# Ten rooms for gathered rows and two slots of split weights in an eight-core decoder kernel

## The chip, the cores and the metric

One Trainium2 chip, 8 cores, one program on all of them. Core i returns the output of tokens 64i to 64i + 63; the first two layers are computed by every core for all 512 tokens. The metric is the device time of the slowest core in microseconds.

## The reference

A decoder trunk of two residual layers over 512 tokens of width 1024, in float32: an attention mixer (forgetting attention and native sparse attention), an expert layer, a recurrent mixer, a second expert layer, and a last RMSNorm. The change is in the first expert layer, which for every token and each of 8 heads picks the best 16 of 16384 one-neuron experts by a product of two sets of 128 keys:

```python
def block(args):
    xb, idb, gb = args
    act = gelu(einsum('btd,bthkd->bthk', xb, u_tab[idb]), approximate=False)
    w = (gb * act).astype(v_tab.dtype)
    return einsum('bthk,bthkd->btd', w, v_tab[idb])
```

idb are the picked experts (8 x 16 = 128 for a token), gb their softmax gates, u_tab and v_tab the tables of 16384 rows of 1024 floats.

## The kernel before

The first expert layer (`peer`) treats the 512 tokens in two ways. The first 128 tokens (one tile, one token in each partition) are *gathered*: for each of 128 picks, a DMA fetches row ids[token, pick] of u_tab, 128 rows of 4 KB, 512 KB, into a room of a ring in SBUF, DVE forms the dot product; after gelu and gate, the rows of v_tab are fetched into rooms of the same ring and DVE adds them, weighted, to an accumulator. That makes 256 rows (called a row below: 512 KB), in an order of batches of 16 (`Gather`). The ring has 9 rooms; row n goes to room n % SLOTS, and POOL issues it once DVE has used row n - SLOTS. The other 384 tokens are *dense*: all 128 x 128 experts are computed by matmuls of u and v, and weighted by a gate matrix that is zero where an expert was not picked.

Float32 precision comes from splitting: each operand of a matmul is a high part (rounded on ACT) and a low part (the difference, on DVE or POOL), and three products are summed.

Three blocks follow each other, with a barrier between them. `peer_pick` finds the picks, and computes the first 46 of the 128 dense activations. `peer_gates` (the *gate stage*) builds the gate matrix and computes 28 more. `peer_dense` (the *dense stage*) computes the last 54 and multiplies all with v.

**Gate stage, `peer_gates`.** 384 tokens in 48 batches of 8. For a batch b, DVE makes four masks (E, I, B1, B2, lines 1977 to 1981) in one of TURNS = 3 slots, PE multiplies them, 16 matmuls into two PSUM banks (L2028, L2029), and ACT copies the banks to a stage buffer (L2064). Four batches fill a stage of 2 MB, which SP stores to HBM (L2101); there are two stage buffers. Between batches the 28 activations are computed: for weight n, SP loads u (a pair of weights, 1 MB, two slots; L2079), ACT rounds it to u_hi (L2042), DVE makes u_lo (`split_u`, L1970), PE runs 24 matmuls (`U(n)`, L2013 to L2015), ACT applies gelu (L2048) and SP stores the pair. u_hi and u_lo have US slots each. The order of each engine is written out by hand:

- PE runs U(n) behind batch at(n) = n * 46 // 24, for n below 24: behind batches 0, 1, 3, 5, ..., 21, 23, 24, 26, ..., 44. The last four follow batch 47.
- DVE waits, for batch b from 3 on, until PE has summed batch b - 3. It splits weight b in the first US batches, and weight n + US in batch at(n) + LOW, LOW = 6, behind the masks of that batch. Every second batch it uses one gathered row (24 in this stage).
- ACT rounds weight n + US behind the gelu of weight n, which stands behind the copies of batch at(n) + 1.
- SP loads the pair of n + 6 in step at(n) + 3 of its own order, and waits there until both weights whose slot the pair takes are split; the stage's store comes behind it in the same step or later.

**Dense stage, `peer_dense`.** 128 steps s; from step 72 on PE also computes U(s + 2). PE multiplies with v (L2214 to L2216, 18 matmuls of 512 columns), ACT and POOL split v (L2240, L2279), DVE weighs (L2311) and splits (L2317) the activations. DVE uses the remaining 232 rows: one a step in steps 4 to 73, then 162 in 50 steps. POOL issues a row when it is no further than SLOTS rows ahead of the first row of the step.

Of the kernel before, what the change touches and what calls it, by code (L numbers as in the profile page):

```python
# [13 lines left out]
P = 128  # L14
# [4 lines left out]
D = 1024  # L19
# [1901 lines left out]
def peer_gates(c, name, hi, lo, A, acts, picks, gates, iota, Gm, G, rows_used, a, acts_stored):  # L1921
# [14 lines left out]
    PAIRS = BATCH // 2  # L1936
    QUADS = TD // PER
    PER_STAGE = STAGE // PER
    US = 3
    EVERY = BATCHES // rows_used  # L1940

    AFTER = 4
# [7 lines left out]
    with ExitStack() as st:  # L1950
        def sb(n, shape, dt=F32):
            return st.enter_context(nc.sbuf_tensor(f"{name}_{n}", shape, dt))
# [3 lines left out]
        u = sb("u", [P, 2, 2, KD, P])  # L1956
        u_hi, u_lo = sb("u_hi", [P, US, KD, P], F32R), sb("u_lo", [P, US, KD, P], F32R)
        u_loaded, stored = ([c.sem(f"{name}_{s}{i}") for i in range(2)] for s in ("u_loaded", "stored"))
# [4 lines left out]
        def columns(x, b):  # L1963
            return bc(x[:, b * BATCH:(b + 1) * BATCH].rearrange("p (t o) -> p t o", o=2).unsqueeze(2), shape)

        @block.vector
        def _(dve):
            def split_u(n):
                dve.wait_ge(S["u_hi"], n + 1)
                dve.tensor_tensor(u_lo[:, n % US], u[:, n // 2 % 2, n % 2], u_hi[:, n % US].bitcast(F32),  # L1970
                                  ALU.subtract).then_inc(S["u_lo"], 1)

            for b in range(BATCHES):
# [7 lines left out]
                dve.tensor_tensor(B2[:, r], E[:, r], columns(gates[1], b), ALU.mult).then_inc(S["made"], 1)  # L1981
                if b < US:
                    split_u(b)
                n = stage_after.get(b - LOW)
                if n is not None and n + US < GATE_AHEAD:
                    split_u(n + US)
                if b % EVERY == EVERY - 1 and b // EVERY < rows_used:
                    G.use(dve, b // EVERY)
            for n in range(max(n for b, n in stage_after.items() if b + LOW < BATCHES) + US + 1, GATE_AHEAD):
                split_u(n)  # L1990
# [350 lines left out]
def peer(c, A):  # L2341

    nc, name = c.nc, "peer0"
    Gm = nc.dram_tensor("gate_matrix", (P, NK // ROWS, STAGES, ROWS, STAGE), F32).ap()
    acts = nc.dram_tensor("acts_ahead", (AHEAD // 2, P, 2, TD), F32).ap()
    ROWS_USED = 24
    with ExitStack() as st:
        def sb(n, shape, dt=F32):
            return st.enter_context(nc.sbuf_tensor(f"{name}_{n}", shape, dt))
        hi, lo = sb("hn_hi", [P, KD, SEQ], F32R), sb("hn_lo", [P, KD, SEQ], F32R)  # L2350
        rows = sb("rows", [P, NG, D])
        ids, row_gates = sb("ids", [P, NG * PH * TOPK], U32), sb("row_gates", [P, NG * PH * TOPK])
        acts_stored = [c.sem(f"{name}_acts_stored{i}") for i in range(3)]
        picks, gates = ([sb(f"{n}{i}", [P, TD], F16) for i in range(2)] for n in ("picks", "gates"))
        iota = sb("iota", [P, NK, 2], F16)
        with ExitStack() as st3:
            W = PickInputs(c, name, st3, A)
            norm_block(c, f"{name}_norm", A["ffn_norm_g0"], hi, lo, W.first_loads, rows)
            peer_pick(c, f"{name}_pick", hi, lo, W, acts, acts_stored, picks, gates, iota, ids, row_gates)
        ring = sb("gather_ring", [P, 9, D])  # L2360
        acc = [[sb(f"gather_acc{t}_{i}", [P, D]) for i in range(2)] for t in range(NG)]
        dots, gather_act, gather_w = (sb(f"gather_{n}", [P, NG * PH * TOPK]) for n in ("dots", "act", "w"))
        G = Gather(c, f"{name}_gather", PH * TOPK, A["peer_u0"], A["peer_v0"], rows, ids, row_gates, c.h,
                   [ring[:, i, :] for i in range(ring.shape[1])], acc, dots, gather_act, gather_w)

        gate_acts = sb("gate_acts", [P, 2, 2, TD])
        gate_acts_stored = [c.sem(f"{name}_gate_acts_stored{i}") for i in range(2)]
        peer_gates(c, f"{name}_gate", hi, lo, A, acts, picks, gates, iota, Gm, G, ROWS_USED, gate_acts,
                   gate_acts_stored)
        peer_dense(c, f"{name}_dense", hi, lo, A, Gm, acts, G, ROWS_USED, gate_acts, gate_acts_stored)  # L2370
# [416 lines left out]
def build(nc, A, out):  # L2787
    with ExitStack() as ctx:
        c = Core(nc, ctx, A)
        c.make_recurrent(ctx)  # L2790
        constants(c, A)
        even_layer(c, A)
        c.end_layer()
        peer(c, A)
        c.end_layer()
        c.make_own(ctx)
        odd_layer(c, A, out)
        c.end_layer()
# [39 lines left out]
```

## Time and profile before

| | us |
|---|---|
| median of 3 runs | 2258.15 |
| lowest and highest | 2247.14, 2369.91 |
| own time of the profiled execution | 2251.17 |
| its span, slowest core (core 1) | 2249.5 |
| spans of the 8 cores | 2214.4 to 2249.5 |
| mean granted TensorE clock, core 1 | 0.908 of 2.4 GHz |

The profile is of one execution and its slowest core. PE is TensorE's matmuls, DVE VectorE, ACT ScalarE, POOL GpSimd and SP the engine that issues most DMAs. A window's granted clock is 1.00 at 2.4 GHz and 0.50 at 1.2 GHz; a DMA share is the mean busy share of the core's 16 DMA engines.

### The profile page before, as it was taken

The page shows a single profiled execution, that of the slowest core. Times are in us where ns is not written, and L with a number is a line of the kernel's source. Part 1 is how long each engine was busy: PE and PEld are TensorE (multiplying, and loading weights), DVE is VectorE, ACT ScalarE, POOL GpSimd, SP SyncE. Part 2 cuts the span into 40 slices and gives each one's busy share as a digit, 9 for nine tenths or more (in the row PEclk, how much of TensorE's full clock was granted, in tenths as well). Part 3 has the DMA queues.
Part 4 walks back from the last instruction along what each step waited for, and adds up shares of the span by engine and source line. Part 5 has one row for each costly group of instructions (what it writes and reads, how often), then busy time and mean ns, then how long its engine had stood idle before and what let it go on. Part 6 is the DMA issues. An engine that isn't in the chain of part 4 may idle for free. (4 is left out here: it accounts for less than half of the span.)

```text
span 2249.5 us, 25740 instructions; the slowest of 8 cores (2214.4 to 2249.5 us)
## 1 busy us (share of the span) xinstructions
PE 1803.4 (80%) x9053; PEld 1498.0 (67%) x9053; DVE 1637.1 (73%) x2857; ACT 760.9 (34%) x1258; POOL 1175.8 (52%) x764
## 2 busy tenths in 40 slices
PE   5897998889999888969999989999999979781000
PEld 4685555679999777867777779888888866540000
DVE  3533555527999598928989979898988865858778
ACT  4143555333333343522333333333333336630000
POOL 2433533244545411037778767777877725516861
PEclk9897999999999999979999999999999989895555
DMA  6331001254434599989899998999999917549996
GB/s 110 69 70 35 1 1 27 70 158 133 137 105 128 178 289 270 278 262 316 299 313 312 310 300 282 329 323 325 323 330 327 319 45 213 149 155 326 322 321 207
DMA packets 253183, 476.10 MB, mean 212 GB/s; under 512 B 33344, under 2 KB 152640, under 8 KB 253056
## 3 DMA queue, kind: packets, MB, share of 16 engines
q1 hardware_dynamic: 197616, 272.58, 40.1%
q0 software_dynamic: 55440, 201.88, 27.7%
q8 instruction: 73, 1.20, 0.2%
q14 instruction: 54, 0.44, 0.1%
HBM read 432.34 MB, written 42.07 MB: 211 GB/s over the span
## 5 line engine op out<-in xcount | busy, mean ns | idle before, releaser
L2279 POOL TENSOR_TENSOR peer_dense_v_lo<-peer_dense_v,peer_dense_v_hi 128x1024 fp32r<-128x1024 f32 x128 | 335.1, 2618 | 265.0 <-ACT peer_dense_v_hi L2240 263.7
L2214 PE MATMUL bank<-peer_dense_v_hi,peer_dense_w_hi 128*128 128x512 f32 x768 | 312.5, 407 | 65.8 <-DVE peer_dense_w_lo L2317 60.9
L2215 PE MATMUL bank<-peer_dense_v_lo,peer_dense_w_hi 128*128 128x512 f32 x768 | 304.9, 397 | 0.0
L2216 PE MATMUL bank<-peer_dense_v_hi,peer_dense_w_lo 128*128 128x512 f32 x768 | 304.5, 397 | 0.0
L2317 DVE TENSOR_TENSOR peer_dense_w_lo<-peer_dense_w,peer_dense_w_hi 128x384 fp32r<-128x384 f32 x128 | 229.9, 1796 | 57.9 <-ACT peer_dense_w_hi L2246 56.3
L2240 ACT ACTIVATE peer_dense_v_hi<-peer_dense_v 128x1024 fp32r<-128x1024 f32 x128 | 135.8, 1061 | 321.1 <-PE bank L2216 249.3
L2214 PEld LDWEIGHTS bank<-peer_dense_v_hi,peer_dense_w_hi 128*128 128x128 f32 x768 | 146.9, 191 | 125.4 <-issue 90.0
L1434 POOL DMA_INDIRECT peer_gather_ring<-in_peer_u,peer_ids x128 | 150.2, 1174 | 131.6 <-DVE peer_gather_dots L1455 95.2
L1467 DVE SCALAR_TENSOR_TENSOR peer_gather_acc<-peer_gather_ring,peer_gather_w,peer_gather_acc 128x1024 f32<-128x1024 f32 x126 | 195.4, 1576 | 25.4 <-DMA peer_gather_ring<-in_peer_v,peer_ids 20.9
L1455 DVE CUSTOM_DVE_ANT_0 peer_gather_ring<-peer_gather_ring,peer_rows 128x1024 f32<-128x1024 f32 x128 | 179.8, 1418 | 29.1 <-DMA peer_gather_ring<-in_peer_u,peer_ids 28.6
L1638 PE MATMUL bank<-peer_hn_hi,peer_pick_w_hi 128*128 128x384 f32 (+1 forms) x496 | 176.1, 355 | 11.3 <-POOL peer_pick_w_lo L1744 7.0
L1434 POOL DMA_INDIRECT peer_gather_ring<-in_peer_v,peer_ids x128 | 161.3, 1260 | 26.7 <-issue 21.5
L1639 PE MATMUL bank<-peer_hn_lo,peer_pick_w_hi 128*128 128x384 f32 (+1 forms) x496 | 174.7, 352 | 0.0
L1640 PE MATMUL bank<-peer_hn_hi,peer_pick_w_lo 128*128 128x384 f32 (+1 forms) x496 | 174.5, 352 | 0.0
L2216 PEld LDWEIGHTS bank<-peer_dense_v_hi,peer_dense_w_lo 128*128 128x128 f32 x768 | 147.4, 192 | 32.6
L1744 POOL TENSOR_TENSOR peer_pick_w_lo<-peer_u,peer_pick_w_hi 128x1024 fp32r<-128x1024 f32 x46 | 113.1, 2463 | 104.8 <-ACT peer_pick_w_hi L1687 104.8
L2215 PEld LDWEIGHTS bank<-peer_dense_v_lo,peer_dense_w_hi 128*128 128x128 f32 x768 | 147.4, 192 | 27.8
L2203 PE MATMUL bank<-peer_hn_hi,peer_dense_u_lo 128*128 128x384 f32 x432 | 145.1, 336 | 0.0
L2201 PE MATMUL bank<-peer_hn_hi,peer_dense_u_hi 128*128 128x384 f32 x432 | 144.9, 335 | 0.0
L2202 PE MATMUL bank<-peer_hn_lo,peer_dense_u_hi 128*128 128x384 f32 x432 | 144.7, 335 | 0.0
L2246 ACT ACTIVATE peer_dense_w_hi<-peer_dense_w 128x384 fp32r<-128x384 f32 x128 | 66.0, 515 | 216.5 <-DVE peer_dense_w L2311 207.3
L1638 PEld LDWEIGHTS bank<-peer_hn_hi,peer_pick_w_hi 128*128 128x128 f32 x496 | 94.3, 190 | 17.0 <-issue 7.2
(464 smaller groups left out, 4422.9 us busy)
## 6 DMA issues: line engine op xcount, KB each, us to landing
peer_dense_v<-in_peer_v SPq DMA_DIRECT2D x64, 1024.0 KB
peer_dense_u<-in_peer_uT SPq DMA_DIRECT2D x27, 1024.0 KB
gate_matrix<-peer_gate_stage SPq DMA_DIRECT2D x12, 2048.0 KB, 19.7
peer_dense_g<-gate_matrix SPq DMA_DIRECT2D x32, 768.0 KB
peer_u<-in_peer_uT SPq DMA_DIRECT2D x23, 1024.0 KB, 6.3
peer_gate_u<-in_peer_uT SPq DMA_DIRECT2D x14, 1024.0 KB
even_w_in<-in_even_w_in SPq DMA_DIRECT2D x22, 512.0 KB, 5.1
lru_w_in<-in_odd_w_in SPq DMA_DIRECT2D x20, 512.0 KB, 6.0
```

What stands on the lines that cost most here:

```text
L1434: pool.indirect_dma_start(self.ring[n % self.SLOTS], None, self.u_tab if side == "u" else self.v_tab, bass.IndirectOffsetOnAxis(ap=self.id ...
L1455: dve.tensor_tensor_reduce(row, row, self.rows[:, k // self.picks, :], 1.0, 0.0, ALU.mult, ALU.add, self.dots[:, k:k + 1]) \
L1467: dve.scalar_tensor_tensor(acc[:], row, w, acc[:], ALU.mult, ALU.add).then_inc(self.used, 1)
L1638: pe.matmul(o, wh, hi[:, k, tokens], start=(k == 0), stop=False)
L1639: pe.matmul(o, wh, lo[:, k, tokens], start=False, stop=False)
L1640: last = pe.matmul(o, wl, hi[:, k, tokens], start=False, stop=(k == KD - 1))
L2203: last = pe.matmul(o, ul, hi[:, k, tokens], start=False, stop=(k == KD - 1))
L2214: pe.matmul(o[:], wh, vh, start=(x == 0), stop=False)
L2215: pe.matmul(o[:], wh, vl, start=False, stop=False)
L2216: last = pe.matmul(o[:], wl, vh, start=False, stop=(x == NK - 1))
L2279: pool.tensor_tensor(v_lo[:, x % 2], v[:, x // 2 % 2, x % 2], v_hi[:, x % 2].bitcast(F32), ALU.subtract).then_inc(S["v_lo"], 1)
L2317: dve.tensor_tensor(w_lo[:, x % 2], w[:, x % 2], w_hi[:, x % 2].bitcast(F32), ALU.subtract).then_inc(S["w_lo"], 1)
```

## The change

The ring of gathered rows has ten rooms instead of nine, and US, the number of slots of u_hi and of u_lo in the gate stage, is 2 instead of 3. A room is 4 KB a partition, and so is a slot of u_hi or u_lo. LOW, at(n), TURNS and the order of the instructions in the text are as before; where US stands in an index or a count, the index moves with it.

```diff
--- before.py
+++ after.py
@@ -1936,7 +1936,7 @@
     PAIRS = BATCH // 2
     QUADS = TD // PER
     PER_STAGE = STAGE // PER
-    US = 3
+    US = 2
     EVERY = BATCHES // rows_used
 
     AFTER = 4
@@ -2357,7 +2357,7 @@
             W = PickInputs(c, name, st3, A)
             norm_block(c, f"{name}_norm", A["ffn_norm_g0"], hi, lo, W.first_loads, rows)
             peer_pick(c, f"{name}_pick", hi, lo, W, acts, acts_stored, picks, gates, iota, ids, row_gates)
-        ring = sb("gather_ring", [P, 9, D])
+        ring = sb("gather_ring", [P, 10, D])
         acc = [[sb(f"gather_acc{t}_{i}", [P, D]) for i in range(2)] for t in range(NG)]
         dots, gather_act, gather_w = (sb(f"gather_{n}", [P, NG * PH * TOPK]) for n in ("dots", "act", "w"))
         G = Gather(c, f"{name}_gather", PH * TOPK, A["peer_u0"], A["peer_v0"], rows, ids, row_gates, c.h,
```

## Rows read from the trace of the kernel before

**Rows 1.** Table by stage, core 1; columns in its first line, times in us.

```profile
core 1: us, PE busy (x) PEld busy (x) DVE busy (x) ACT busy (x) POOL busy (x), PEclk, DMA share, GB/s
...
765.00:978.00 213.00, 177.51 (x1440) 170.69 (x1440) 176.00 (x269) 87.48 (x152) 26.84 (x24) 0.92 1.01 271
978.00:1828.00 850.00, 784.72 (x3598) 660.82 (x3599) 718.37 (x659) 268.90 (x373) 619.81 (x360) 0.98 0.92 303
```

**Rows 2.** Groups of instructions, gate stage (columns as on the page).

```profile
L2064 ACT ACTIVATE peer_gate_stage<-bank 128x512 f32<-128x512 f32 x96 | 50.4, 602 | 82.7 <-DMA gate_matrix<-peer_gate_stage 73.9 <-PE bank L2029 8.8
...
L1970 DVE TENSOR_TENSOR peer_gate_u_lo<-peer_gate_u,peer_gate_u_hi 128x1024 fp32r<-128x1024 f32 x28 | 34.1, 1222 | 17.4 <-ACT peer_gate_u_hi L2042 17.4
L1977 DVE TENSOR_TENSOR peer_gate_E<-peer_iota,peer_picks 128x1024 f16<-128x1024 f16 x48 | 33.1, 689 | 9.3 <-PE bank L2029 8.7 <-PEq L1550 0.6
```

**Rows 3.** Timeline of DVE, then ACT, gate stage: start, length, engine, line [idle before].

```profile
780.15 0.68 DVE L1977 TENSOR_TENSOR peer_gate_E<-peer_iota,peer_picks 128x1024 f16<-128x1024 f16 x1
...
915.32 0.68 DVE L1977 TENSOR_TENSOR peer_gate_E<-peer_iota,peer_picks 128x1024 f16<-128x1024 f16 x1
...
917.73 1.22 DVE L1970 TENSOR_TENSOR peer_gate_u_lo<-peer_gate_u,peer_gate_u_hi 128x1024 fp32r<-128x1024 f32 x1
...
922.42 0.68 DVE L1977 TENSOR_TENSOR peer_gate_E<-peer_iota,peer_picks 128x1024 f16<-128x1024 f16 x1
...
957.89 2.37 DVE L1970 TENSOR_TENSOR peer_gate_u_lo<-peer_gate_u,peer_gate_u_hi 128x1024 fp32r<-128x1024 f32 x2
...
977.52 0.49 ACT L2048 ACTIVATE peer_gate_acts<-bank 128x384 f32<-128x384 f32 x1 [3.67 <-PE bank L2015]
```

**Rows 4.** Timeline of DVE and PE around splits, U and batches.

```profile
774.31 1.23 DVE L1970 TENSOR_TENSOR peer_gate_u_lo<-peer_gate_u,peer_gate_u_hi 128x1024 fp32r<-128x1024 f32 x1 [6.07 <-ACT peer_gate_u_hi L2042]
...
775.68 0.66 PE L2013 MATMUL bank<-peer_hn_hi,peer_gate_u_hi 128*128 128x384 f32 x1 [5.58 <-DVE peer_gate_u_lo L1970]
...
782.23 0.42 PE L2013 MATMUL bank<-peer_hn_hi,peer_gate_u_hi 128*128 128x384 f32 x1
...
786.48 0.24 PE L2028 MATMUL bank<-peer_gate_B,peer_gate_I 128*128 128x128 f16 x1
...
825.38 0.24 PE L2028 MATMUL bank<-peer_gate_B,peer_gate_I 128*128 128x128 f16 x1
...
826.52 0.69 DVE L1977 TENSOR_TENSOR peer_gate_E<-peer_iota,peer_picks 128x1024 f16<-128x1024 f16 x1 [1.28 <-PE bank L2029]
...
956.90 0.29 PE L2028 MATMUL bank<-peer_gate_B,peer_gate_I 128*128 128x128 f16 x1 [2.45 <-DVE peer_gate_B L1981]
```

**Rows 5.** Timeline of SP's queue: two stores of the gate matrix.

```profile
797.33 0.76 SPq L2101 DMA_DIRECT2D gate_matrix<-peer_gate_stage  x1
...
896.92 1.08 SPq L2101 DMA_DIRECT2D gate_matrix<-peer_gate_stage  x1
```

**Rows 6.** Page, part 6: size and us to landing of the gate matrix's stores.

```profile
gate_matrix<-peer_gate_stage SPq DMA_DIRECT2D x12, 2048.0 KB, 19.7
```

**Rows 7.** Windows of 2.5 us, columns of rows 1: core 1, then core 7.

```profile
957.50:960.00 2.50, 2.50 (x18) 2.50 (x16) 2.50 (x4) 1.92 (x4) 0.00 (x0) 0.50 1.17 313
...
952.50:955.00 2.50, 0.16 (x3) 0.00 (x0) 2.50 (x6) 2.03 (x3) 0.00 (x0) 1.00 1.15 347
955.00:957.50 2.50, 2.39 (x25) 2.39 (x26) 2.50 (x5) 1.09 (x2) 0.00 (x0) 1.00 1.15 361
```

**Rows 8.** The same table, two stretches of the dense stage, core 1.

```profile
1345.00:1375.00 30.00, 30.00 (x152) 27.24 (x152) 28.43 (x29) 12.30 (x18) 17.60 (x10) 0.99 0.78 257
1405.00:1795.00 390.00, 363.93 (x1812) 324.77 (x1811) 338.33 (x338) 126.58 (x176) 294.60 (x182) 1.00 0.99 328
```

**Rows 9.** Waits of DVE and of PE, dense stage: total us, times, longest us.

```profile
DVE peer_gather_ring L1455 <- DMA peer_gather_ring<-in_peer_u,peer_ids: 28.6, 18, 2.6
...
DVE peer_gather_acc L1467 <- DMA peer_gather_ring<-in_peer_v,peer_ids: 20.9, 17, 2.9
...
PE bank L2214 <- DVE peer_dense_w_lo L2317: 60.9, 39, 15.6
```

## The prediction

> **What bounds the kernel now.** I read the table by stage first, since the edit touches one stage with its split slots and two with its ring. The first expert layer is two stages on that table: the gate stage (765 to 978 us) and the dense stage (978 to 1828 us) [rows 1]. The rest, 765 us ahead and 422 us behind, holds neither ring nor split slots and keeps its time.
>
> Gate stage, 213 us. The grouped lines [rows 2] show DVE's work: four mask operations of 0.69 us for each of 48 batches, 28 splits of 1.22 us, besides 24 gathered rows. The timeline of DVE [rows 3] shows how they follow each other where nothing waits: masks 2.41 us from start to start (915.32 to 917.73), and two batches with one split and one row in 7.10 us (915.32 to 922.42); so a split and a row take (7.10 - 4.82) / 2 = 1.14 us each. 176 of 213 us of DVE are busy; its last batch is done at 957.9. PE needs less: one U (24 matmuls of 384 columns) takes 786.48 - 782.23 = 4.25 us at the full clock [rows 4], a batch some 0.9, so 6.1 us of the 7.10. The third actor is the store of the gate matrix: SP issues 2 MB every four batches, at 797.33 first and at 896.92 for the seventh time, one in 16.6 us [rows 5], and ACT waits 73.9 us for it in sum [rows 2]. Four batches of DVE take 14.2 us, so DMA paces the first half and DVE the second.
>
> Dense stage. From 1405 to 1795 us the DMA engines are 0.99 busy at 328 GB/s, PE 364 of 390 us [rows 8]. DVE waits 28.6 + 20.9 = 49.5 us for gathered rows, PE 60.9 us for DVE's w_lo [rows 9]. The same answer for 978 to 1345 us names no wait for a row.
>
> **The change, part by part.**
>
> (1) One slot fewer. No instruction is added or removed; what moves is *when* DVE splits. DVE splits weight n + US in batch at(n) + 6, PE uses weight m right behind batch at(m), with at(n) = 46n/24 rounded down: 0, 1, 3, 5 ... 23, 24, 26 ... 44. With US = 3, weight m is split in batch at(m-3) + 6, which is at(m) or one batch later. With US = 2 it is at(m-2) + 6: at(m) + 2 for most m, at(m) + 3 for m = 2, 13 and 14. DVE may make batch b only when PE has done batch b-3. So PE stands at U(m) with two batches made and unused, until DVE has gone through masks of batch at(m)+2 and the split; and two DVE batches on, DVE stands until PE has done U(m) and the batch behind it. The two engines, which overlap today, take turns.
>
> The turn, from the end of one split to the end of the next: 0.14 us until PE starts (split ends at 775.54, PE starts at 775.68), 4.25 us U, 1.14 us from the first matmul of the next batch to the DVE operation that it releases (825.38 to 826.52), then 2.41 + 1.22 us masks and split: 9.16 us [rows 3, 4], for 7.10. The row of a batch (1.14 us) and the other batch's masks fit under U. Start: at 780.15 DVE has done batches 0 and 1 and one row [rows 3]; five batches, two rows and the split bring the split of weight 2 to 780.15 + 12.05 + 2.28 + 1.22 = 795.7. Up to weight 23 there are 21 turns, 20 of 9.16 us and one (13 to 14, where the distance is three batches) of 11.57: 990.5. Behind it U(23) 4.4 us, three batches 2.8, U(24) to U(27) at 24 x 0.174 = 4.2 each, 16.7: 1014.4, and the last gelu 0.5. Today that gelu ends at 978.0 [rows 3]. **+37 us.** What follows it (DMA of the dense stage's first tiles) is late by as much.
>
> (2) The clock. In each turn PE is idle from the end of the second batch (0.14 + 4.25 + 2 x 0.92 + 0.2 = 6.4 us) to the next start (9.3): 2.9 us. On core 1 the trace has an idle gap of 2.45 us ahead of 956.90, and the granted clock is 0.5 (1.2 GHz) behind it [rows 4, 7]; on core 7 PE is idle for about as long (busy 0.16 of the 2.5 us at 952.5) and the clock stays at 1.00 (2.4 GHz). Over the eight cores I found 13 gaps of 2 to 3 us in this stage and 9 falls; these two cores are the two kinds. A fall lasted 3.5 to 7 us, 4 us of it under work on the mean, which then takes twice as long: 2 us lost. Today most of that lies beside a busy DVE; in the turns it is on the path. 21 x 0.7 x 2.0 = **+29 us**; bounds 0 (no gap brings a fall) and 21 x 2.6 = 55 us.
>
> (3) SP. The load of a pair of weights waits for a split that now comes one weight later, and the store of the gate matrix stands behind that load in the same queue. The split is that of batch e+4 where e is the last batch of the stored stage; ACT needs the buffer again for batch e+5, and PE needs ACT's copy of it for batch e+8, which it reaches in the third turn, 23 us after that split. The stores take 19.7 us to land at the median [rows 6], at a pace of 16.6 us; the new pace is 4 x 9.16 / 1.92 = 19.1 us. So it fits, with 3 us to spare: 0 us; bounds 0 and, with two us missing at each of ten stores, +20. ACT's wait of 73.9 us should shrink. Cover: if a store takes over 22 us, the excess is on the path.
>
> (4) The tenth room. It adds no gather and no byte. One row of 512 KB more is ahead when the row rate rises (1 row a step, later 162 rows in 50 steps): 0.52 MB / 328 GB/s = 1.6 us, and of the 1% in which DMA is not busy (4 us) a third: **-3 us**. Lower end: all of PE's waits for w_lo but the first (15.6 us, the stage's start), -45 us. A loss is excluded beyond some 2 us, since the bytes are the same and one more row ahead of a weight load delays it by 1.6 us once. I take -3 because 0.99 busy is the row nearest to the question. At 1345 to 1375 us, DMA 0.78 busy, PE has no gap [rows 8]. In the gate stage the ring is never waited for by DVE.
>
> The Trainium skill (Perfetto Trace Analysis, Optimization Strategy) says that the same gap repeating on the engine that should be saturated can mean too few buffers for the next tile, and (Identifying the Most-Contended Engine) that DMA is judged by its share of HBM's rate and not by occupancy. By its 358 GB/s, 328 GB/s is 92%, which would leave an estimated 31 us of the 390 to be won, where the row of busy DMA leaves 4.
>
> **Sum**, against the profiled execution (span 2249.5, own time 2251.2, 7 us under the median shown): 2251.2 + 37 + 29 + 0 - 3 = 2314 us.
>
> **Rivals.**
> - *Turns, clock stays up.* For: 4 of 13 gaps brought no fall. Against: the other nine. 2251 + 37 - 3 = 2285.
> - *The room pays* (the other side: not slower). Place: DVE's 35 waits for rows, all behind 1345 us, 1.4 us each, all shorter than the 2.8 us (9 us a step, 3.24 rows) by which a row is now asked for earlier. If DMA can take it, they all go, PE's with them: -45, and 2251 + 37 + 29 - 45 = 2272. It decides from 21 us on, where the result falls under 2% of 2251 (2296). Against: DMA 0.99 busy. This is the case that the page's rule gives.
> - *Transfers pace it anyway.* The lock costs nothing where the stores are slower than it. At 16.6 us a stage against 19.1 they are not, and in the last 60 us DVE runs at 14.2. Should a store need 19 us of DMA time of its own, gate stage +20 at most over today: 2268.
> - *Both worse*: a fall in every turn and stores late by 2 us: 2251 + 37 + 55 + 10 - 3 = 2350.
> - *It does nothing*: the distances above would have to be hidden by a queue that I do not see; 2249.
>
> **Chances.** Forecast (2295 to 2335) 0.50; clock stays up 0.20; room pays 0.10; transfers pace 0.07; both worse 0.10; nothing 0.03. Range 2266 to 2350. A measurement of this kernel tells about 2% from no change, 45 us. Slower by more: most of the forecast's case, both worse and a little of the second, 0.58; within 0.38; faster 0.04, as even the full gain of the room does not pay for the turns.
>
> **What would show it.** In the profile after: DVE's mask operations waiting for PE's gate matmuls once for each weight by 2.0 us (today 8.7 us in all), PE's U waiting for DVE's u_lo 21 times by 2.9 us (today once); gate stage about 279 us, up from 213; PEclk there at 0.80 to 0.85 for 0.92; ACT's wait for the store under 74 us. In the dense stage 850 us less 3, DMA still 0.99, DVE's waits for rows near 45 us. I am wrong if PE's waits for u_lo are not there, if the clock stays at 1.00 across these gaps, or if the dense stage is shorter by over 15 us.

## The result and the profile after

The changed kernel takes 2327.16 us (median of 5 runs, lowest 2323.97) where the kernel before takes 2253.18 us: ratio 1.0356, 95% interval 1.0324 to 1.0387. In some runs the cores of one die, or of both, show a lower granted clock and the time is some per cent longer; such runs count in the medians here and below but not in the ratios and profiles, so a ratio is not the quotient of two medians. Forecast was 2314 us, 13 us less. The profiled execution has a span of 2325.5 us on its slowest core, core 4.

The table by stage of core 4, to be laid beside [rows 1] (columns as there):

```profile
core 4: us, PE busy (x) PEld busy (x) DVE busy (x) ACT busy (x) POOL busy (x), PEclk, DMA share, GB/s
766.00:1053.00 287.00, 209.77 (x1440) 202.20 (x1440) 177.26 (x268) 87.13 (x152) 27.22 (x24) 0.82 0.70 201
1053.00:1900.00 847.00, 778.54 (x3600) 656.01 (x3600) 714.25 (x661) 268.95 (x372) 633.09 (x360) 0.98 0.93 304
```

All of the loss is in the gate stage. Counted from DVE's first mask to the last gelu's start, it takes 286.4 us on core 4 and 211.8 us on core 1 of before, +74.6; by core it was 203.1 to 211.8 us (mean 207.1) and is 286.2 to 287.6 (mean 286.6). The spread between cores is gone too. DVE's work is the same 177 us. The dense stage (first to last matmul with v) has a mean of 827.1 us over the cores, 827.8 before: the tenth room bought nothing that shows.

The groups of the gate stage, for [rows 2], and PE's first matmul of U:

```profile
L2013 PE MATMUL bank<-peer_hn_hi,peer_gate_u_hi 128*128 128x384 f32 x224 | 96.5, 431 | 74.1 <-issue 70.1 <-DVE peer_gate_u_lo L1970 4.0
...
L2064 ACT ACTIVATE peer_gate_stage<-bank 128x512 f32<-128x512 f32 x96 | 52.2, 604 | 182.6 <-PE bank L2029 165.6 <-DMA gate_matrix<-peer_gate_stage 17.0
...
L1970 DVE TENSOR_TENSOR peer_gate_u_lo<-peer_gate_u,peer_gate_u_hi 128x1024 fp32r<-128x1024 f32 x28 | 34.2, 1221 | 16.2 <-ACT peer_gate_u_hi L2042 16.2
L1977 DVE TENSOR_TENSOR peer_gate_E<-peer_iota,peer_picks 128x1024 f16<-128x1024 f16 x48 | 33.1, 689 | 88.1 <-PE bank L2029 87.3 <-PEq L1550 0.8
```

DVE's masks wait 87.3 us for PE, in 21 waits; it was 8.7 us. PE's U waits 74.1 us; most of that is put down to "issue", which is what a wait looks like whose releaser the trace does not name. ACT hardly waits for stores any more (17.0 us on core 4 for 73.9 on core 1, on the mean core 3.2 for 67.7) but for PE.

One turn, DVE and then PE, where [rows 3, 4] show the free run:

```profile
858.79 1.22 DVE L1970 TENSOR_TENSOR peer_gate_u_lo<-peer_gate_u,peer_gate_u_hi 128x1024 fp32r<-128x1024 f32 x1
...
867.06 0.69 DVE L1977 TENSOR_TENSOR peer_gate_E<-peer_iota,peer_picks 128x1024 f16<-128x1024 f16 x1 [3.50 <-PE bank L2029]
...
869.47 1.22 DVE L1970 TENSOR_TENSOR peer_gate_u_lo<-peer_gate_u,peer_gate_u_hi 128x1024 fp32r<-128x1024 f32 x1
```

```profile
860.11 0.41 PE L2013 MATMUL bank<-peer_hn_hi,peer_gate_u_hi 128*128 128x384 f32 x1 [2.86 <-issue]
...
870.79 0.57 PE L2013 MATMUL bank<-peer_hn_hi,peer_gate_u_hi 128*128 128x384 f32 x1 [2.85 <-issue]
```

Split to split 10.68 us, PE idle for 2.86 us (2.9 was forecast), and DVE idle for 3.50 until PE has done U and a batch. The clock across the same turn, in windows of 2.5 us (for [rows 7]):

```profile
857.50:860.00 2.50, 0.00 (x0) 0.00 (x0) 2.50 (x5) 1.80 (x3) 0.00 (x0) 1.00 1.10 344
860.00:862.50 2.50, 2.39 (x9) 2.42 (x10) 2.50 (x6) 0.00 (x0) 1.08 (x1) 0.63 1.19 266
862.50:865.00 2.50, 2.50 (x12) 2.50 (x11) 1.06 (x2) 0.00 (x0) 0.07 (x1) 0.69 1.09 190
865.00:867.50 2.50, 2.50 (x35) 2.34 (x34) 0.44 (x1) 0.00 (x0) 0.00 (x0) 1.00 0.96 334
867.50:870.00 2.50, 0.44 (x8) 0.26 (x5) 2.50 (x5) 1.49 (x4) 0.00 (x0) 1.00 0.09 36
```

The clock is still at 2.4 GHz (1.00) while PE is idle. Here it falls to 1.2 GHz about half a microsecond after U has started, which gives the 0.63 of the second window, and comes back at about 864. Over all cores the fall came between 0.8 us before U's start and 1.1 us after it. At the end DMA is all but idle (0.09 busy), in a stage that kept it 1.01 busy. Most turns took 10.4 to 10.7 us, about each fifth 11.9, and the one across three batches 13.1. Stores of the gate matrix (for [rows 5, 6]) come one in 21 to 24 us and land sooner:

```profile
849.82 0.52 SPq L2101 DMA_DIRECT2D gate_matrix<-peer_gate_stage  x1
871.19 0.52 SPq L2101 DMA_DIRECT2D gate_matrix<-peer_gate_stage  x1
```

```profile
gate_matrix<-peer_gate_stage SPq DMA_DIRECT2D x12, 2048.0 KB, 14.5
```

The dense stage's waits, for [rows 9]:

```profile
DVE peer_gather_acc L1467 <- DMA peer_gather_ring<-in_peer_v,peer_ids: 29.3, 19, 3.0
DVE peer_gather_ring L1455 <- DMA peer_gather_ring<-in_peer_u,peer_ids: 27.1, 21, 2.4
...
PE bank L2214 <- DVE peer_dense_w_lo L2317: 64.3, 41, 15.3
```

56.4 us of waiting for rows on core 4; over the eight cores 48.8 us at the mean, 50.6 before.

### The profile page after: what moved, and what is told of

It is laid out like the page before. It is cut to its first block and busy times, and to the rows that moved or that the text cites. A ratio compares the mean times of both kernels' runs of the same rounds, so it can differ in the third digit from the quotient of the medians.

```text
span 2325.5 us, 25741 instructions; the slowest of 8 cores (2302.1 to 2325.5 us)
## 1 busy us (share of the span) xinstructions
PE 1825.6 (79%) x9053; PEld 1521.6 (65%) x9053; DVE 1637.5 (70%) x2857; ACT 760.4 (33%) x1258; POOL 1216.1 (52%) x764
## 5 line engine op out<-in xcount | busy, mean ns | idle before, releaser
L2317 DVE TENSOR_TENSOR peer_dense_w_lo<-peer_dense_w,peer_dense_w_hi 128x384 fp32r<-128x384 f32 x128 | 223.0, 1742 | 56.7 <-ACT peer_dense_w_hi L2246 55.3
L1434 POOL DMA_INDIRECT peer_gather_ring<-in_peer_u,peer_ids x128 | 159.8, 1248 | 159.0 <-DVE peer_gather_dots L1455 120.6
L1455 DVE CUSTOM_DVE_ANT_0 peer_gather_ring<-peer_gather_ring,peer_rows 128x1024 f32<-128x1024 f32 x128 | 196.4, 1544 | 27.2 <-DMA peer_gather_ring<-in_peer_u,peer_ids 27.1
L1467 DVE SCALAR_TENSOR_TENSOR peer_gather_acc<-peer_gather_ring,peer_gather_w,peer_gather_acc 128x1024 f32<-128x1024 f32 x126 | 185.8, 1500 | 31.8 <-DMA peer_gather_ring<-in_peer_v,peer_ids 29.3
L2013 PE MATMUL bank<-peer_hn_hi,peer_gate_u_hi 128*128 128x384 f32 x224 | 96.5, 431 | 74.1 <-issue 70.1
## 6 DMA issues: line engine op xcount, KB each, us to landing
peer_dense_v<-in_peer_v SPq DMA_DIRECT2D x64, 1024.0 KB, 10.7
gate_matrix<-peer_gate_stage SPq DMA_DIRECT2D x12, 2048.0 KB, 14.5
peer_dense_g<-gate_matrix SPq DMA_DIRECT2D x32, 768.0 KB, 13.1
```

Of the source, the lines that this page charges most:

```text
L1434: pool.indirect_dma_start(self.ring[n % self.SLOTS], None, self.u_tab if side == "u" else self.v_tab, bass.IndirectOffsetOnAxis(ap=self.id ...
L1455: dve.tensor_tensor_reduce(row, row, self.rows[:, k // self.picks, :], 1.0, 0.0, ALU.mult, ALU.add, self.dots[:, k:k + 1]) \
L1467: dve.scalar_tensor_tensor(acc[:], row, w, acc[:], ALU.mult, ALU.add).then_inc(self.used, 1)
L2317: dve.tensor_tensor(w_lo[:, x % 2], w[:, x % 2], w_hi[:, x % 2].bitcast(F32), ALU.subtract).then_inc(S["w_lo"], 1)
```

## The experiments

"Gate" and "dense" below are the means over the cores of the two stretches defined above, "row waits" those of DVE for gathered rows within the second. The first four kernels ran on a chip where the kernel before takes 2230.9 us, the next four where it takes 2252.0, the last two where it takes 2251.3; times are medians and compare within a chip only. The profile of before in the first line is of yet another chip, so a difference of a few us of gate or dense stage to it tells nothing.

| kernel | time, us | ratio to before (95%) | gate | dense | row waits |
|---|---|---|---|---|---|
| before | 2253.2 | 1 | 207.1 | 827.8 | 50.6 |
| after | 2327.2 | 1.0356 (1.0324 to 1.0387) | 286.6 | 827.1 | 48.8 |
| e1 two slots, nine rooms | 2320.9 | 1.0397 (1.0361 to 1.0434) | 286.4 | 817.6 | 42.2 |
| e2 three slots, LOW = 8 | 2312.1 | 1.0366 (1.0331 to 1.0401) | 284.4 | 819.1 | 44.1 |
| e3 ten rooms, order of before | 2233.6 | 1.0016 (0.9989 to 1.0043) | 205.2 | 815.9 | 41.9 |
| e4 gap filled | 2280.4 | 1.0217 (1.0187 to 1.0248) | 251.2 | 818.7 | 44.0 |
| e5 two slots, LOW = 4 | 2256.3 | 1.0029 (1.0004 to 1.0053) | 210.8 | 829.5 | 47.0 |
| e6 seven rooms | none | none | 205.5 | 832.7 | 68.3 |
| e7 dense without u loads | 2218.6 | 0.9875 (0.9844 to 0.9906) | 204.7 | 796.6 | 11.2 |
| e8 third stage buffer | 2249.1 | 0.9998 (0.9973 to 1.0022) | 205.8 | 829.7 | 45.9 |
| e9 two slots, LOW = 5 | 2255.3 | 1.0033 (0.9998 to 1.0067) | 208.8 | 828.1 | 52.0 |
| e10 three slots, LOW = 7 | none | none | 211.5 | 827.8 | 47.2 |

e6 and e10 have two times each that compare, too few for an interval: 2252.3 and 2255.0 us, and 2252.7 and 2263.2 us. e7 leaves out most loads of u in the dense stage, so its output is another. In e8 the row waits are those for both tiles that hold rooms there: 27.0 us for the six of `gather_ring` and 18.9 for the four of `more_rooms`.

**e1.** One half of the change alone.

```diff
-        ring = sb("gather_ring", [P, 10, D])
+        ring = sb("gather_ring", [P, 9, D])
```

> The changed kernel with the ring back at nine rooms: the slot's half of the change alone. Theory A (the tenth room is worth nothing, DMA is at its rate): 2327 us within 8, dense stage 826 us as before and after, DVE's waits for rows in the dense stage within 10 us of those with ten rooms. Rival B (the room does pay and the gate stage hid it): 15 to 45 us above the changed kernel, all of it in the dense stage, 2342 to 2372 us.

Theory A: the slot alone costs all of it, and nine rooms do what ten do (dense 817.6 us beside 815.9 in e3, on one chip). The 2327 us and 826 us expected were those of the other chip; by the ratios the intervals of this kernel and of the changed one overlap.

**e2.** The third slot kept, the order made late.

```diff
-    LOW = 6
+    LOW = 8
```

> The kernel before, three slots and nine rooms, with LOW = 8: DVE splits weight m two batches behind the one after which PE wants it, as in the changed kernel, but with the third slot in place. Theory A (the order, not the memory, costs: DVE and PE take turns): gate stage 280 to 290 us for 212 before, in all about 2325 us, 21 waits of DVE's masks for PE, and a clock fall in each turn. Rival C (what costs is the missing slot, by ACT's later rounding and SP's later loads): gate stage 205 to 220 us, in all 2245 to 2265 us.

Gate stage 284.4 us with three slots in place. Its DVE, core 7:

```profile
DVE peer_gate_E L1977 <- PE bank L2029: 85.2, 20, 7.3
DVE peer_gate_u_lo L1970 <- ACT peer_gate_u_hi L2042: 12.5, 3, 5.2
```

The same waits as after (87.3 us, 21). The time, 2312.1 us for the 2325 expected on the other chip, is 1.0366 of before, as the changed kernel's is 1.0356. So it is the distance between DVE's split and PE's use that costs, and the slot only by setting it. Rival C falls.

**e3.** The ring alone (`[P, 10, D]`), with memory that the order does not need: three slots of u_hi, two of u_lo.

```diff
-    US = 3
+    US, LO = 3, 2
...
+                if n >= LO:
+                    dve.wait_ge(S["act"], n - LO + 1)
-                dve.tensor_tensor(u_lo[:, n % US], ...
+                dve.tensor_tensor(u_lo[:, n % LO], ...
...
-                if b < US:
+                if b < US and b != LO:
                     split_u(b)
+                if b == LO + 1:
+                    split_u(LO)
```

> Ten rooms, three slots of the high parts and two of the low parts, splits by DVE in the batches of the kernel before (that of weight 2 one batch later, since its slot is free only then). Same memory as the changed kernel's, same order as before. Theory A: gate stage within 6 us of before (203 to 212 by core), dense stage unchanged, 2251 us within 10. Rival B (the room pays): 15 us or more under before. Rival C (any two-slot scheme costs, since the low part must wait for PE): gate stage over 230 us.

Ten rooms and no loss, and no gain either: 1.0016, the interval holds 1. A low part needs only two slots, as U(m-2) is done when DVE comes to split weight m: of DVE's splits only the last two, behind batch 47, are put down to a wait for PE, on every core.

**e4.** PE given something to do in the gap.

```diff
+    FILL = 15
...
-                pe.wait_ge(S["u_hi"], n + 1)
-                pe.wait_ge(S["u_lo"], n + 1)
...
+                for _ in range(FILL if 2 <= n < SPREAD else 0):
+                    pe.matmul(o, hi[:, 0, tokens][:, 0:P], hi[:, 0, tokens], start=True, stop=True)
+                pe.wait_ge(S["u_hi"], n + 1)
+                pe.wait_ge(S["u_lo"], n + 1)
```

> The changed kernel; PE runs 15 further matmuls of 384 columns (2.6 us at the full clock) on operands that are there already, into the bank that U(n) overwrites, before it waits for the low part of weights 2 to 23. The output does not change. Theory A' (of the 11.06 us a turn 9.16 are the order's and the rest is the clock's fall in every gap of 2.5 us): the clock stays at 1.00, turns of 9.2 us, gate stage 247 to 252 us for 286.6, in all 2285 to 2292 us. Rival D (the clock does not matter, something else is late by 1.8 us a turn, such as ACT's copies): 22 turns stay over 10.7 us and the time at 2320 us or above.

Three splits in a row and the wait between two of them, and the clock over the stage (core 6; the line numbers are one higher):

```profile
858.54 1.22 DVE L1971 TENSOR_TENSOR peer_gate_u_lo<-peer_gate_u,peer_gate_u_hi 128x1024 fp32r<-128x1024 f32 x1
...
865.29 0.69 DVE L1978 TENSOR_TENSOR peer_gate_E<-peer_iota,peer_picks 128x1024 f16<-128x1024 f16 x1 [1.98 <-PE bank L2032]
...
867.70 1.22 DVE L1971 TENSOR_TENSOR peer_gate_u_lo<-peer_gate_u,peer_gate_u_hi 128x1024 fp32r<-128x1024 f32 x1
...
876.86 1.22 DVE L1971 TENSOR_TENSOR peer_gate_u_lo<-peer_gate_u,peer_gate_u_hi 128x1024 fp32r<-128x1024 f32 x1
```

```profile
765.00:1016.00 251.00, 232.11 (x1763) 221.71 (x1764) 177.38 (x268) 86.64 (x151) 26.43 (x24) 0.95 0.79 230
```

Turns of 9.16 us, with DVE waiting 1.98 us in this one (18 of its 21 waits are of 2.0 us on core 7): the terms of the sum, to the hundredth. On core 2 the one turn across three batches took 11.59 us, where the sum has 11.57. Some 330 added matmuls make the gate stage 35 us shorter; the clock was the second term, and rival D falls. In the turns the clock fell once on cores 2 and 7, at the first of them, and twice on the others, the second time at 906 to 912 us, where the turn across three batches ends. 2280.4 us is under the 2285 to 2292 expected, since this chip is the faster one: it is 49.5 us over before, where e1, with the clock's falls and nine rooms, is 90.0.

**e5 and e9.** The changed kernel with the order set right for two slots.

```diff
-    LOW = 6
+    LOW = 4
```

e9 has `LOW = 5` in its place.

> The changed kernel with LOW = 4: with two slots DVE again splits weight m in the batch behind which PE wants it (one later for 2, 13 and 14). Theory A: the turns are gone, so most of the 79 us of the gate stage come back. What stays by theory A is that ACT rounds weight m only behind the gelu of m-2, three batches before instead of five, so its wait of up to 10 us for each store is covered by less: gate stage 215 to 235 us, 1 to 3 waits of DVE for u_hi a stage buffer, in all 2240 to 2262 us where before has 2231. Rival C (two slots cost by themselves): gate stage over 260 us, in all over 2285 us.

> The changed kernel with LOW = 5: with two slots DVE splits weight m one batch behind the one after which PE wants it (two for 2, 13 and 14). Theory A (it is the distance of two batches that makes the engines take turns: at a distance of one, DVE may go two batches on before it needs anything behind U(m), and 2 x 2.41 + 2 x 1.14 = 7.1 us cover U and two batches, 6.1 us): three turns at most, gate stage 205 to 218 us, total within 12 us of before. Rival G (the price grows with the distance from the first batch on): gate stage 235 us or more, total 25 us or more over before.

At a distance of none (e5) or one batch (e9) the turns are gone: 210.8 and 208.8 us of gate stage, e5 below the 215 to 235 expected. DVE's waits for u_hi have grown: 28.2 us in e5 (core 0), 22.4 in e9 (core 3), 17.4 before (core 1). That they make the 0.3% by which e5 and e9 are behind is likely but not shown; e9's interval just reaches 1. Rival G falls: one batch of lateness costs nothing that can be told.

**e6.** Fewer rooms: `[P, 9, D]` becomes `[P, 7, D]`.

> The kernel before with seven rooms instead of nine. Theory A1 (the dense stage is at the DMA engines' rate, so no room buys or costs time): within 5 us of before, DVE's waits for rows in the dense stage 40 to 60 us. Rival B' (nine is just enough, and the tenth was past the knee): 10 us or more over before, and waits for rows of 80 us or more.

Row waits rise to 68.3 us on the mean core, above the 40 to 60 of theory A1 and below the 80 of its rival. The time hardly follows them: 2252.3 and 2255.0 us for 2252.0, with no interval. Two rooms fewer cost 18 us of waits and some 3 to 5 us of dense stage, beside the 827.8 to 829.7 us of e5, e8, e9 and e10 on the same chip.

**e7.** Less for DMA to do.

```diff
-                sp.dma_start(u[:, q % 2], A["peer_uT0"][j:j + 2].rearrange("j p k i -> p j k i")) \
+                some = slice(0, P if q < 2 else 16)
+                ks = slice(0, KD if q < 2 else 1)
+                sp.dma_start(u[some, q % 2, :, ks], A["peer_uT0"][j:j + 2, some, ks].rearrange("j p k i -> p j k i")) \
```

> The kernel before; in the dense stage only the first two pairs of u weights are loaded in full, the others by 16 KB each, so 25 of its 258 MB are not moved and the later activations are computed from weights of earlier steps (the output is another). Nothing else is taken out. Theory A1 (DMA paces steps 72 to 128, at 9.0 us a step for 8.1 of PE): DVE's waits for rows fall from 50 us to under 15, and the dense stage is 25 to 50 us shorter. Rival E (the waits are latency of single gathers, not rate): they stay above 30 us and the dense stage within 10 us.

The late dense stage and its waits, core 2, for [rows 8, 9]:

```profile
1405.00:1765.00 360.00, 359.83 (x1818) 327.12 (x1817) 348.95 (x334) 127.94 (x177) 302.58 (x177) 1.00 0.83 281
```

```profile
DVE peer_gather_ring L1455 <- DMA peer_gather_ring<-in_peer_u,peer_ids: 9.5, 4, 4.6
...
DVE peer_gather_acc L1467 <- DMA peer_gather_ring<-in_peer_v,peer_ids: 1.8, 3, 0.8
```

With 25 MB less, DMA is 0.83 busy, the waits for rows fall from 50.6 to 11.2 us, PE has no gap, and the dense stage is 31 us shorter (the time 33 us, on one chip). The rooms were nine as before. So those waits are DMA's rate and not the latency of single gathers (rival E), and that is why a room buys nothing.

**e8.** The memory used otherwise: six rooms while the gate matrix is built, ten behind it, and three stage buffers.

```diff
-    US = 3
+    US, LO, SB = 3, 2, 3
...
-        stage = sb("stage", [P, 2, NK, STAGE])
+        stage = sb("stage", [P, SB, NK, STAGE])
...
+        more = sb("more_rooms", [P, 4, D])
+        G.ring = G.ring + [more[:, i, :] for i in range(4)]
...
-        ring = sb("gather_ring", [P, 9, D])
+        ring = sb("gather_ring", [P, 6, D])
```

> Six rooms in the gate stage and ten in the dense stage, two slots of the low and three of the high parts, and the room that this frees used for a third buffer of the gate matrix's stage. Theory A2 (in the gate stage of the kernel before, ACT's 74 us of waiting for stores is DMA's rate in the first half, and only partly a lack of buffers): ACT's wait falls below 30 us, the gate stage is 190 to 203 us for 205 to 207, in all 3 to 15 us under before. Rival F (rate alone): ACT's wait stays over 50 us and the time within 3 us.

ACT in the gate stage, core 6 (L2051 rounds u_hi, L2073 copies to the stage buffer):

```profile
ACT peer_gate_u_hi L2051 <- DMA peer_gate_u<-in_peer_uT: 103.0, 14, 11.6
ACT peer_gate_stage L2073 <- PE bank L2038: 12.7, 6, 5.4
```

The wait for stores is gone, as A2 had it, and a wait of 103 us for weights stands in its place (28.3 us on core 1 of before), at DMA 1.03 busy; the time is 0.9998 of before, as rival F had it. Each was right on one of two counts. With DMA over 1.0 busy in both kernels the limit is most likely the rate, which shows wherever the next transfer is waited for; no run took transfers out of this stage. In the dense stage its ten rooms leave 45.9 us of row waits, about what e10 has with nine (47.2).

**e10.** The knee from the other side, with three slots.

```diff
-    LOW = 6
+    LOW = 7
```

> The kernel before with LOW = 7: distance of one batch (two for weights 3, 13, 14 and 15), three slots, nine rooms. Theory A: no turns but near those four weights, 4 x 2 to 4 us at most; DVE's waits for u_hi (17 us on core 1 of before) become shorter, since each split comes one batch later: gate stage 200 to 216 us, total within 8 us of before. Rival G: gate stage 240 us or more.

211.5 us of gate stage. There are no turns: DVE's masks wait 18.2 us for PE on the mean core (7.3 before, 87.1 after), in single waits and not once for each weight. DVE's waits for u_hi fall from 13.9 to 7.3 us, as expected. One of its two times is 12 us over before, more than the 8 expected. Between a distance of one batch (211.5) and of two (e2, 284.4) lie 73 us.

No version with the same output beats the kernel before: e3, e5, e8 and e9 are level with it or 0.3% behind.

## Why the prediction was right, and where not

**(1) The order**, forecast +37 us. The mechanism is shown. The distance makes it (e2, e5, e9, e10), at 9.16 us a turn (e4). Start: the split of weight 2 was forecast at 795.7 us and ended at 794.5. The turns from weight 2 to 23 took 232.2 us on core 4, of which 194.8 are the order's. The 37 us hold beside core 1 of before, from which the 978.0 us were read and whose gate stage was the longest of the eight: e4's 251.2 us are 39 over its 211.8. Beside the mean core they are 44 over before's 207.1, and 46 over e3's 205.2 on e4's own chip, where the time is 49.5 us over before. So how well 37 fits hangs on the core it was read from.

**(2) The clock**, forecast +29 us. The mechanism is shown by e4; the size was off, because the step "21 x 0.7 x 2.0" is wrong in its factor 0.7. I had counted 9 falls in 13 gaps of 2 to 3 us (the traces have 14 such gaps at the full clock), but in the turns the clock fell every time, 22 of 22 on each of the eight cores, at 1.8 us each for the 2.0: (232.2 - 194.8) = 37 us, and 1.7 more in the last four U, which took 26.1 us from the last turn to the end, for 24.4. That is 10 of the 13 us by which 2314 fell short, and the 3 us of (4) are the rest. The gaps of before, 2.45 us for most, brought a fall less often than those of 2.86 us; what makes the difference no run tested.

**(3) SP's queue**, forecast 0. Right: stores land in 14.5 us for 19.7 at one in 21 us, ACT's wait for them is 17.0 us. The clock's falls gave them more time than the 19.1 us forecast, but in e4, at turns of 9.16 us, ACT waited 38.5 us for stores on the mean core and the turns did not lengthen, so the room was there at the forecast pace too.

**(4) The tenth room**, forecast -3 us with -45 as the other end. Nothing: e1 and e3 on one chip, 817.6 and 815.9 us of dense stage, with row waits of 42 us in both. e7 shows the gap to be of transfers: with less to load the waits went at nine rooms. The Trainium skill (Perfetto Trace Analysis, Optimization Strategy) says that a repeated gap can mean too few buffers; by the measurements it does not in this ring. The Trainium skill's other rule (Perfetto Trace Analysis, Identifying the Most-Contended Engine: DMA judged by its share of HBM's rate) would have left an estimated 31 us to be won; a room won none of them, where the measured 0.99 busy had left 4.

Of the signs, "PE waiting for DVE's u_lo 21 times" is in the trace under another name (issue, 70.1 us in 22), and DVE's waits are 4.2 us and not 2.0 each, as they hold the slower clock as well: 2.0 us in e4. The gate stage is 286.4 us for 279, its granted clock 0.82 in the 0.80 to 0.85 forecast, and DMA in the dense stage is 0.99 busy from 1500 to 1700 us (core 4). The rivals: *clock stays up* is what e4 makes true by hand, and its gate stage (251.2 us) is 2 us over 212 + 37; *transfers pace it anyway* is out, since DMA was 0.70 busy; *both worse* was half there, with a fall in every turn and no late store.

What stays open: what the 0.3% of e5 and e9 is, and how few rooms it takes before the time suffers clearly; e6 has too few times to say.

## What to carry to other kernels

Where the order of engines is written out by hand, a buffer count stands in two roles: how much memory, and how far ahead a producer works. If slots go, move the producer's place by as many steps (here a slot is one weight, two batches: LOW = 4; LOW = 5 did as well), or take them from the operand that needs none of the lead (here u_lo). In this kernel repeated waits for transfers, with DMA 0.99 busy, were no lack of buffers; taking bytes out told so before any memory was spent on them.

## What the runs showed of the hardware

An idle gap on TensorE, behind 6 us of matmuls or more, brought the clock to 1.2 GHz in 22 of 22 turns on each of the eight cores: 19 of the gaps were 2.86 us long, the others 3.77, 5.26 and 6.4 to 7.1. With 15 matmuls on operands already there in the gap, the clock fell once in the turns on two cores and twice on six. In the turns the clock's cost repeats in a pattern of five (four of 10.4 to 10.7 us, one of 11.9), broken by the turn across three batches, on every core.
